# Transposing attention weights by DMA in a streaming-encoder layer on eight cores

## The diff under test

P is transposed by a DMA of the sync queue, from SBUF to SBUF, one for each pair of heads and step. It waits for the second exponential of the pair and for the value product that last read PT. TensorE no longer transposes P and ScalarE no longer copies it out of PSUM. The value product of pair 0 moves from its own step to the next one, after the first projection piece, that of pair 1 from after the first to after the third piece; output scaling and output transposes move a step later. The copies of K and Q (from group 1 on), V and the recurrence's inputs are all made by ScalarE, where half of them were VectorE's. The bias tables of groups 2 and 3 are loaded between the transposes. The hunks left out rename semaphores, move the output of the last two steps into the next stage in the same order, and drop the unused PSUM view.

```diff
@@ -121,7 +121,9 @@
 
 def on_dve(name):
 
-    if name[0] in ("K", "Q", "J"):
+    if name[0] == "J" or (name[0] in ("K", "Q", "V") and name[1] > 0):
+        return False
+    if name[0] in ("K", "Q"):
         return name[-1] == 1
     if name[0] == "V":
         return name[2] % 2 == 1
...
@@ -630,15 +629,28 @@
             s.wait_ge(v_ln.h, v_ln.at("b", T - 4 if T < 14 else T - 2))
             x_load(T)
 
-        for ga in range(4):
-            if ga == 0:
-                s.wait_ge(pe_ds.h, pe_ds.at("h", 3, 1))
-            elif ga == 1:
-                s.wait_ge(v_ln.h, v_ln.at("b", 15))
-            else:
-                s.wait_ge(v_add.h, v_add.at(ga - 2, 15, 1))
+        def btab_load(ga):
             for h in range(4):
                 btab_in[ga % 2][h].inc(s.dma_start(out=btab[ga % 2][:, h, :], in_=biasd[ga * 4 + h]), ga, by=16)
+
+        def p_turn(ga, T, pair):
+            s.wait_ge(a_exp.h, a_exp.at(ga, T, 2 * pair + 1))
+            if T > 8 or ga > 0:
+                s.wait_ge(pe_o.h, pe_o.at("a", *((ga, T - 1) if T > 8 else (ga - 1, 15)), pair))
+            pt_in[pair].inc(s.dma_start_transpose(out=PTb[pair][:].rearrange("p h (j q) -> p (h j) q", q=128), in_=Pb[pair][:].rearrange("p h u -> p (h u)")),
+                            ga, T, by=16)
+
+        s.wait_ge(pe_ds.h, pe_ds.at("h", 3, 1))
+        btab_load(0)
+        s.wait_ge(v_ln.h, v_ln.at("b", 15))
+        btab_load(1)
+        for ga in range(4):
+            for T in range(8, 16):
+                p_turn(ga, T, 0)
+                p_turn(ga, T, 1)
+            if ga < 2:
+                s.wait_ge(v_add.h, v_add.at(ga, 15, 1))
+                btab_load(ga + 2)
         s.wait_ge(a_mod.h, a_mod.at("T2"))
         mod_out[1].inc(s.dma_start(out=mscr[32:64, :], in_=modT[32:64, :]), "all", by=16)
         s.wait_ge(mod_out[1].h, mod_out[1].at("all"))
...
@@ -947,18 +959,6 @@
                 mm = pe.matmul(S3[:, hd * 640 + lo:hd * 640 + hi], qz[par][hd][:, pr, off:off + 128], kT[par][:, pr, off + lo:off + hi], start=True, stop=True)
             pe_s.inc(mm, ga, T, pair)
 
-        def p_tr(ga, T, pair):
-            was = (ga, T) if pair == 1 else before_a(ga, T)
-            if was is not None:
-                pe.wait_ge(a_pt.h, a_pt.at(*was, 1 - pair))
-            else:
-                pe.wait_ge(a_h.h, a_h.at("x", 15, 1))
-            for hd in range(2):
-                pe.wait_ge(a_exp.h, a_exp.at(ga, T, 2 * pair + hd))
-                for jb in range(5):
-                    mm = pe.transpose(psP[:, hd, jb * 128:(jb + 1) * 128], Pb[pair][:, hd, jb * 128:(jb + 1) * 128], ident_b[:])
-            pe_pt.inc(mm, ga, T, pair)
-
         def p_v(ga, T, pair):
             par = ga % 2
             if T == 8 and pair == 0:
...
@@ -971,9 +971,7 @@
                     pe.wait_ge(v_on.h, v_on.at("copy", *was))
                 else:
                     pe.wait_ge(a_mod.h, a_mod.at("T1"))
-            elif before_a(ga, T) is not None:
-                pe.wait_ge(a_oT.h, a_oT.at("a", *before_a(ga, T)))
-            pe.wait_ge(a_pt.h, a_pt.at(ga, T, pair))
+            pe.wait_ge(pt_in[pair].h, pt_in[pair].at(ga, T))
             for hd in range(2):
                 h = 2 * pair + hd
                 for jb in range(5):
...
@@ -982,8 +980,10 @@
 
         def o_tr(ga, T):
             pe.wait_ge(v_on.h, v_on.at("onb", ga, T))
+            if before_a(ga, T) is not None:
+                pe.wait_ge(a_oT.h, a_oT.at("a", *before_a(ga, T)))
             for a2 in range(2):
-                mm = pe.transpose(psb[7][:, 512 + a2 * 128:512 + (a2 + 1) * 128], onb[T % 2][:, a2 * 128:(a2 + 1) * 128], ident_b[:])
+                mm = pe.transpose(psb[5][:, a2 * 128:(a2 + 1) * 128], onb[T % 2][:, a2 * 128:(a2 + 1) * 128], ident_b[:])
             pe_tr.inc(mm, "onb", ga, T)
 
         for ga in range(4):
...
@@ -999,18 +999,17 @@
                     scores(ga, T, 0)
                 piece(0)
                 if was is not None:
-                    p_v(*was, 1)
+                    p_v(*was, 0)
                 piece(1)
                 scores(ga, T, 1)
-                p_tr(ga, T, 0)
+                if was is not None and before_a(*was) is not None:
+                    o_tr(*before_a(*was))
                 piece(2)
-                p_v(ga, T, 0)
+                if was is not None:
+                    p_v(*was, 1)
                 piece(3)
                 if s < 7 or ga < 3:
                     scores(*((ga, T + 1) if s < 7 else (ga + 1, 8)), 0)
-                p_tr(ga, T, 1)
-                if was is not None:
-                    o_tr(*was)
 
 
         def tr_at(n, p):
...
@@ -1442,7 +1443,7 @@
             elif kind == "V":
                 ins = act(vt[par][:, arg[0] - 4, :], bank[:, 0:256], AF.Copy)
             else:
-                ins = act(isb[:, ga - 8, 0:512], bank, AF.Copy)
+                ins = act(isb[:, ga - 8, arg[0] * 512:(arg[0] + 1) * 512], bank, AF.Copy)
             a_ev.inc(ins, kind, ga, *arg)
 
         proj("K", 0, 1, 0)
...
@@ -1470,15 +1471,8 @@
             a.wait_ge(v_max.h, v_max.at(ga, T, h))
             was = before_a(ga, T)
             if was is not None:
-                a.wait_ge(pe_pt.h, pe_pt.at(*was, h // 2))
+                a.wait_ge(pt_in[h // 2].h, pt_in[h // 2].at(*was))
             a_exp.inc(act(Pb[h // 2][:, h % 2, :], sS[:, h % 2, :], AF.Exp, scale=-1.0, bias=nmx[:, T % 2, h:h + 1], accum_out=ssum[:, T % 2, h:h + 1]), ga, T, h)
-
-        def p_out(ga, T, pair):
-            a.wait_ge(pe_pt.h, pe_pt.at(ga, T, pair))
-            was = before_a(ga, T)
-            if was is not None:
-                a.wait_ge(pe_o.h, pe_o.at("a", *was, pair))
-            a_pt.inc(act(PTb[pair][:], psP, AF.Copy), ga, T, pair)
 
         def o_rstd(ga, T):
             a.wait_ge(v_on.h, v_on.at("x", ga, T))
...
@@ -1489,7 +1483,7 @@
         def o_out(ga, T):
             a.wait_ge(pe_tr.h, pe_tr.at("onb", ga, T))
             a_oT.inc(act(oT[:, ga * 2:ga * 2 + 2, (T - 8) * 128:(T - 7) * 128],
-                         psb[7][:, 512:768].rearrange("p (a t) -> p a t", a=2), AF.Copy), "a", ga, T)
+                         psb[5][:, 0:256].rearrange("p (a t) -> p a t", a=2), AF.Copy), "a", ga, T)
 
         for ga in range(4):
             for s in range(8):
...
@@ -1498,17 +1492,16 @@
                 ends = [u[:-2] for u in attn_units(ga, s) if u[-1] == 16 and not on_dve(u[:-2])]
                 p_exp(ga, T, 0)
                 p_exp(ga, T, 1)
-                proj(*ends[0])
-                p_out(ga, T, 0)
+                for u in ends[:len(ends) // 2]:
+                    proj(*u)
+                if was is not None and before_a(*was) is not None:
+                    o_out(*before_a(*was))
+                p_exp(ga, T, 2)
+                p_exp(ga, T, 3)
+                for u in ends[len(ends) // 2:]:
+                    proj(*u)
                 if was is not None:
                     o_rstd(*was)
-                p_exp(ga, T, 2)
-                p_exp(ga, T, 3)
-                if len(ends) == 2:
-                    proj(*ends[1])
-                p_out(ga, T, 1)
-                if was is not None:
-                    o_out(*was)
 
 
         def r_f(n, hh):
...
@@ -1964,16 +1956,12 @@
             for s in range(8):
                 T = 8 + s
                 was = before_a(ga, T)
-                ends = [u[:-2] for u in attn_units(ga, s) if u[-1] == 16 and on_dve(u[:-2])]
                 add_max(ga, T, 0)
+                if was is not None and before_a(*was) is not None:
+                    o_scale(*before_a(*was))
+                add_max(ga, T, 1)
                 if was is not None:
                     o_square(*was)
-                if len(ends) == 2:
-                    proj(*ends[0])
-                add_max(ga, T, 1)
-                if was is not None:
-                    o_scale(*was)
-                proj(*ends[-1])
 
         v_state.inc(v.memset(ps[4][64:128, 0:256], 0.0), "at0")
 
```

More of the change, by code:

```diff
@@ L314, in emit_program @@
     psb = [p.bitcast(BF16) for p in ps]
-    psP = H3[:].bitcast(BF16)[:, 0:2048].rearrange("p (b c) -> p b c", b=2)[:, :, 0:640]
     def sig(name):
@@ L347, in emit_program @@
     row_in = [sig("row_in%d" % i) for i in range(2)]
+    pt_in = [sig("pt_in%d" % i) for i in range(2)]
     o_out = [sig("o_out%d" % i) for i in range(2)]
@@ L354, in emit_program @@
     pe_s = sig("pe_s")
-    pe_pt = sig("pe_pt")
     pe_o = sig("pe_o")
@@ L368, in emit_program @@
     a_exp = sig("a_exp")
-    a_pt = sig("a_pt")
     a_oT = sig("a_oT")
@@ L1041, in ds_o @@
             pe.wait_ge(v_tok.h, v_tok.at("r", n, p))
-            pe.wait_ge(a_ev.h, a_ev.at("J", 8 + T8, 0))
-            pe.wait_ge(v_ev.h, v_ev.at("J", 8 + T8, 1))
+            pe.wait_ge(a_ev.h, a_ev.at("J", 8 + T8, 1))
             if not last_of_group(n, p):
@@ L1079, in pe_prog @@
             if n == 0:
-                p_v(3, 15, 1)
+                p_v(3, 15, 0)
+                o_tr(3, 14)
```

(10 more changed lines are left out.)

## What the kernel has to compute

```python
CHUNK = 64; N_PAST_CHUNKS = 8; BAND = 576; ATTN_HEADS = 16; ATTN_HEAD_DIM = 64
def one_chunk(args):
    n, qc = args
    kb = lax.dynamic_slice_in_dim(k_pad, n * CHUNK, BAND, axis=1)
    vb = lax.dynamic_slice_in_dim(v_pad, n * CHUNK, BAND, axis=1)
    s = jnp.einsum('bthd,bjhd->bhtj', qc, kb).astype(jnp.float32) * scale + bias
    s = jnp.where(valid, s, -jnp.inf)
    p = jax.nn.softmax(s, axis=-1).astype(vb.dtype)
    return jnp.einsum('bhtj,bjhd->bthd', p, vb)
...
o_a = _rmsnorm(o_a, attn_gain.reshape(ATTN_HEADS, ATTN_HEAD_DIM))
```

## Where the time went without the edit

| | before |
|---|---|
| time, median of 3 runs | 1978.65 us (1978.17 to 1979.08) |
| span of the profiled execution | 1977.9 us (cores: 1970.5 to 1977.9) |
| TensorE matmul busy | 1808.6 us (91%) |
| VectorE busy | 846.3 us (43%) |
| ScalarE busy | 602.1 us (30%) |
| weight queue (q0) | 167.79 MB, 53.6% of the 16 DMA engines |
| hardware queues (q1) | 79.50 MB, 12.5% |
| the chain that ended last, by engine | PE 74%, DMA 12%, DVE 6% |

### Profiler output for the unedited kernel

How to read it: one execution, slowest core, us unless ns; L and a number is a source line. 1 busy time by engine, 2 the same in 40 slices (tenths; PEclk the granted TensorE clock), 3 DMA queues, 4 the chain that set the end, 5 groups by cost and what they waited for, 6 DMA issues and landing times.

```text
span 1977.9 us, 32784 instructions; the slowest of 8 cores (1970.5 to 1977.9 us)
## 1 busy us (share of the span) xinstructions
PE 1808.6 (91%) x12284; PEld 987.0 (50%) x12284; DVE 846.3 (43%) x1419; ACT 602.1 (30%) x1225; POOL 177.3 (9%) x330
## 2 busy tenths in 40 slices
PE   0167999999999999998989999999999999999997
PEld 0154666575766566554444444444444444444443
DVE  2025664688888836665787000100100000023068
ACT  2025461566667646663346000000000000000000
POOL 2101010101010020100010100110000001000000
PEclk9978999999999999999999999999999999999999
DMA  9999643476846296649793695764554456775676
GB/s 194 167 207 214 129 95 75 71 124 105 154 75 99 44 155 102 98 77 213 235 180 117 107 149 86 123 105 71 107 85 65 68 82 111 160 155 116 120 196 208
DMA packets 67418, 249.38 MB, mean 126 GB/s; under 512 B 8032, under 2 KB 8512, under 8 KB 61888
## 3 DMA queue, kind: packets, MB, share of 16 engines
q0 software_dynamic: 46080, 167.79, 53.6%
q1 hardware_dynamic: 21184, 79.50, 12.5%
HBM read 391.91 MB, written 23.12 MB: 210 GB/s over the span
## 4 chain that ended last, share of the span: by engine, by line
PE 74%; DMA 12%; DVE 6%; issue 3%; ACT 3%; another core or an unknown queue 1%; SPq 1%; POOL 0%; DVEq 0%; ACTq 0%; POOLq 0%
PE pp_S L1241 15%; PE pp_ps L1241 15%; PE pp_ps L792 9%; PE pp_ps L788 8%; PE pp_S L1256 4%; PE pp_H L1256 4%; DMA sb_slot<-w_ada 4%; PE pp_ps L1256 3%; PE pp_S L788 2%; PE pp_S L792 2%; PE pp_H L959 2%; PE pp_S L947 2%; DMA sb_xb<-xs 2%; DMA sb_x1p<-xs 2%; DMA sb_half<-w_in 1%
## 5 line engine op out<-in xcount | busy, mean ns | idle before, releaser
L1241 PE MATMUL pp_S<-sb_h2T,sb_half 128*128 128x512 bf16 x1408 | 312.8, 380 | 6.6 <-ACT sb_h2T L1300 6.6
L1241 PE MATMUL pp_ps<-sb_h2T,sb_half 128*128 128x512 bf16 x1408 | 311.0, 379 | 0.0
L788 PE MATMUL pp_ps<-sb_hT,sb_half 128*128 128x512 bf16 x1104 | 254.8, 383 | 2.1 <-DVE sb_hT L1763 2.1
L1241 PEld LDWEIGHTS pp_S<-sb_h2T,sb_half 128*128 128x128 bf16 x1408 | 137.4, 98 | 171.8 <-issue 9.5
L1241 PEld LDWEIGHTS pp_ps<-sb_h2T,sb_half 128*128 128x128 bf16 x1408 | 136.9, 98 | 163.9
L788 PEld LDWEIGHTS pp_ps<-sb_hT,sb_half 128*128 128x128 bf16 x1104 | 104.9, 99 | 117.2 <-issue 6.8
L792 PE MATMUL pp_ps<-sb_half,sb_hT 128*128 128x256 bf16 x1344 | 160.2, 273 | 0.0
L2165 DVE TENSOR_TENSOR sb_actT<-sb_sgb,pp_S 128x512 bf16<-128x512 f32 x44 | 30.2, 687 | 261.4 <-PE pp_S L1241 261.4
L2165 DVE TENSOR_TENSOR sb_actT<-sb_sgb,pp_ps 128x512 bf16<-128x512 f32 x44 | 30.2, 687 | 260.9 <-PE pp_ps L1241 260.9
L792 PEld LDWEIGHTS pp_ps<-sb_half,sb_hT 128*128 128x128 bf16 x1344 | 128.6, 98 | 14.9
L1256 PE MATMUL pp_H<-sb_ringE,sb_actT 128*128 128x512 bf16 x528 | 129.5, 379 | 0.0
(11 more groups left out here) (212 smaller groups left out, 2352.8 us busy)
## 6 DMA issues: line engine op xcount, KB each, us to landing
sb_half<-w_f POOLq DMA_DIRECT2D x88, 512.0 KB, 12.7
sb_slot<-w_ada POOLq DMA_DIRECT2D x64, 512.0 KB, 16.4
sb_half<-w_in POOLq DMA_DIRECT2D x64, 512.0 KB, 16.1
sb_ringE<-w_f POOLq DMA_DIRECT2D x44, 512.0 KB, 10.1
sb_xb<-xs SPq DMA_DIRECT2D x16, 1024.0 KB, 18.7
sb_slot<-w_o POOLq DMA_DIRECT2D x20, 512.0 KB, 20.6
sb_adaR<-w_adam POOLq DMA_DIRECT2D x16, 512.0 KB, 10.2
sb_x1p<-xs SPq DMA_DIRECT2D x8, 1024.0 KB, 13.7
```

The lines of the kernel that those rows point to most:

```text
L788: mm = pe.matmul(bank, w[:, kc, c0:c0 + 128], hT[tg][:, kc, :], start=kc == 0, stop=kc == 15)
L1241: mm = pe.matmul(ps[b_ + part], slot8[2 * i + part][:, kc, c0:c0 + 128], h2T[:, kc, th_ * 512:(th_ + 1) * 512], start=kc == 0, stop=kc == 15)
```

## On the chip

New time over old: 1.0594, so slower.

The kernel with the change took 2098.62 us (median of 5) against 1978.63 us before (median of 5): a ratio of 1.0594 (1.0577 to 1.0611), so 6% slower. The span of the profiled execution grew from 1977.9 to 2090.9 us, by 113.0 us. The attention steps account for it: from the first to the last exponential it was 331.7 us (360.0 to 691.7) and is now 445.1 us (356.0 to 801.1), 113.4 us more. What comes before got 4.0 us shorter and what follows 3.6 us longer.

The account below looks back on a forecast made before the run. TensorE was taken to bound the attention steps before, transpose landings after: 11.9 us per step, +48 us over 32 steps, plus a few us for delayed weights, gave 2030 us, range 1958 to 2180 us, chance of slower 0.58.

Parts of the forecast that it names:

- Every landing takes 10 us, so the step becomes 11.9 us and 32 steps give 48 us: Attention steps: each 320 KB transpose lands in 10 us, plus 1.9 us makes an 11.9 us step; +48 us over 32.
- A transpose writes in pieces of 256 bytes, so it will not be quicker than the plain bias table, 10 us: Attention weight transposes: written in 256-byte pieces, each expected no quicker than the 320 KB plain bias table's 10.0 us.
- Weights delayed by 21 MB of further traffic: Weight loads during the attention steps: 21 MB more DMA traffic delays them, adding a few us beyond the 48 us.
- From the exponentials to the value product there are some 7.4 us of room: Each attention half step: the transpose has some 7.4 us between the exponentials and the value product.
- The chain from one addition of the scores to the next, through their single buffer, allows 9.9 us per step and so a gain of 15 us: Attention steps: the single SBUF score buffer allows about 9.9 us per step instead of 10.5, some 15 us gained in all.
- The strongest way to the other side: Attention steps: transfers land in 4 to 6 us and hide, the score chain sets about 1963 us; chance of faster 0.38.

## Looking back

### Why the forecast had the right side and too small a size

The forecast was slower, 2030 us, within 1958 to 2180 us; it came to 2098.62 us. The side was right, the loss 120 us and not 51 us.

**The main cause.** Each attention weight transpose writes pieces of 256 bytes, 80 to each DMA engine. While a burst of weight loads is queued on GpSimd's queue, the engines serve the two queues one packet for one, and a weight packet has some 3.7 KB. A transpose that meets a burst therefore waits for nearly the whole burst: 13.8 us behind four loads of 512 KB, 20.2 us behind six, 25.0 us behind eight, against a median of 4.2 us. The value product then waits, and with it TensorE: 118.5 us in 11 waits during the attention steps, 122.6 us with one more right behind them. With the transpose replaced by a plain copy of the same bytes in 8 packets per engine that wait was 36.0 us and the kernel took 2003.6 us; with a plain transfer in the same 256-byte pieces, without transposing, it was 113.0 us and 2078.7 us; with most of the stage's weight loads cut to an eighth it was 35.9 us and 1991.3 us. So it takes many packets and a burst of large ones together; the transposing isn't needed. With all weights loaded, but one load at a time, the waits on the transposes were 23.2 us; that kernel took 2069.0 us because TensorE then waited 73 us for weights.

**The sum.** The stage from first to last exponential grew by 113.4 us, from 331.7 to 445.1 us. The waits are 118.5 us of it. The second part is the clock: TensorE restarts after the long stalls at the lower level. In one stall it was busy 1.63 of 15.5 us, and these are the stretches after it:

```profile
407.00:412.00 5.00, 4.64 (x21) 2.10 (x22) 0.00 (x0) 2.11 (x5) 0.00 (x0) 0.50 0.47 91
412.00:420.00 8.00, 8.00 (x73) 5.50 (x72) 6.73 (x11) 4.40 (x11) 0.00 (x0) 1.00 0.27 53
```

The granted clock is 0.50, so 1.2 GHz, until about 412 us, and eight projection matmuls took 3.41 us there, 1.73 us at 2.4 GHz. The Trainium skill, in "TensorE: Matmul & The Clock Gate", Part 1, says that the clock isn't raised by need: the gated, halved clock is what an idle TensorE is left with, and activity releases it. The trace agrees, with 0.50 and then 1.00. Over the attention steps TensorE was busy 42.4 us at the lower level; at half the speed, half of that, an estimated 21.2 us, is the price. What is left, 445.1 - 118.5 - 21.2 = 305.4 us, is 26 us less than the 331.7 us before.

The same sum over the other kernels, always from first to last exponential, gives nearly the same rest. With cut weight loads it is 345.3 us less 31.7 us of waits and half of 14.3 us, 306.5 us; with the plain copy 359.2 us less 33.8 us and half of 41.3 us, 304.7 us; with the plain 256-byte pieces 434.3 us less 109.0 us and half of 40.5 us, 305.1 us; with one load at a time 421.8 us less 23.2 us, 75.0 us of waits for weights and half of 42.4 us, 302.4 us. So waits and clock account for the differences between these five kernels, and 25 to 29 us is what the work lost in each.

**"Every landing takes 10 us, so the step becomes 11.9 us and 32 steps give 48 us": this step failed.** It took the 10.0 us of the bias tables, also 320 KB each but issued four at a time, for all 64 transfers. Measured is a split: 4.2 us in the middle, 3.3 us at the least, and seventeen of 11 to 26 us. The loss isn't spread over 32 steps but sits in the collisions with bursts. The term was 48 us and measured 118.5 us of waits and about 21 us of lower clock, which the forecast had put at nothing. (Its 48 us also go with the measured step of 331.7 / 32 = 10.4 us; from the 10.5 us that it stated, 11.9 us is 1.4 us more and 32 steps give 45 us.) The side of the forecast rested on this term. No transpose away from a burst took 10 us; the loss came from those that met one, so that the side was right is in part luck.

**"A transpose writes in pieces of 256 bytes, so it will not be quicker than the plain bias table, 10 us": half right.** By itself it was quicker, 4.2 us. Beside a burst the pieces are the whole matter, but the forecast had only named them, and hadn't asked what a small packet costs against a full queue. The profile before had the figures: 7894 weight packets, 54.6% of 16 engines for 340 us, so 54.6% x 340 x 16 / 7894 = 0.38 us each; and 80 turns of that are an estimated 30 us, more than was left of any burst, so the transfer ends with the burst.

**"Weights delayed by 21 MB of further traffic": didn't come about.** In the kernel with the change the view of TensorE's waits in the attention steps has no wait for weights.

**"From the exponentials to the value product there are some 7.4 us of room": fits.** The ordinary landings of 4.2 us cost nothing. With cut loads TensorE was busy 113.42 of 118.10 us, and before the first burst with whole loads landings of up to 8.05 us made no wait over 1.0 us.

**"The chain from one addition of the scores to the next, through their single buffer, allows 9.9 us per step and so a gain of 15 us": right per step, too small in all.** Where nothing collided the step was 9.84 us, but before it had been 10.69 us in the same 12 steps, not 10.5 us; that is 27 us over 32 steps, and the sum above gives 25 to 29 us.

**The strongest way to the other side (it lands in 4 to 6 us and hides, 1963 us)** described most transfers rightly, and would have needed the weights to arrive without bursts; no run here shows the whole stage so with the weights still in time.

### What to carry to other kernels

Before a transfer goes onto a path that has to be quick, count its packets per DMA engine and look at what else is queued in the same microseconds: beside a full queue it cost one foreign packet for each of its own here, whatever its bytes. Count the clock too: with the plain copy the waits were only 36.0 us, none over 4.2 us, and TensorE was still busy 41.3 us at the lower clock. The mean share of the DMA engines (0.58 before the change) says nothing of that, since the loads come in bursts; the few longest landings decide, and the room has to cover those, not the median. Spreading the bursts is a trade: one load at a time took the waits on the transposes from 122.6 to 23.2 us and made 73 us of waits for weights; two or three at a time were not tried.

### What the runs showed of the hardware

- Two queues on the same DMA engines go one packet for one packet, small or large: 203 of 256 bytes to 202 of about 3.7 KB in 4 us, with the transpose as with a plain transfer in 256-byte rows (177 to 178). The Trainium skill, "DMA: Bandwidth & Descriptors", section "Queues, rings and completion order", says that an engine goes round between queues by packets, each of several descriptors. The taking of turns is borne out, but the equal counts alone don't tell how long a turn is. The order of the single records does: within the long landings of the kernel with the change, 569 records of 4 bytes end a weight load on one engine; 501 of them are followed after 6 ns by a record of 256 bytes, and 438 of these, 14 ns further on, by the next weight record of 4096 bytes. So a turn of the transpose's queue is a single piece of 256 bytes here, not several.
- A transfer issued into a burst waited 4 to 5 us for its first packet, against 1.1 us with no weights under way: a plain copy issued at 457.20 us had 2 packets by 462 us. This wasn't expected, and it made a copy of 8 packets per engine land mostly in 8 to 11 us in place of 5 to 6 us.
- The sync engine itself was held while its queue was jammed: the issue of a transpose takes 1.35 us in the middle and 15.4 us at the most. The plain transfer in 256-byte pieces took 0.59 us to issue and 4.3 us at the most, and its landings were as long.
- The transpose of 320 KB lands in 3.3 us at the least, the plain copy in 2.4 us. The Trainium skill, "Advanced Engine Details and Errata", section "X-Bar Transpose (TRN2)", calls transposes as fast as regular DMAs; unloaded the two are 0.9 us apart here, but within bursts of six loads it was 20 against 10 us. That gap goes with the packets, as the plain transfer in 256-byte pieces took 20 us as well; by itself that one landed in 3.1 us at the least.
